# Routing by batches of token tiles, one multiply behind the up projection, one token group at the start

### What is the reference?

```python
qkv = jax.nn.silu(causal_depthwise_conv(jnp.concatenate([q, k, v], axis=-1), conv_w))
...
q = apply_rope(heads(q), pos) * (HEAD_DIM ** -0.5)
...
h = layer_norm(DEEPNORM_ALPHA * x + mix, ln1_g[l], ln1_b[l])
p_group = jax.nn.softmax(jnp.einsum('nd,dg->ng', xt, router_w1).astype(f32) + router_b1.astype(f32), axis=-1)
pg, gsel = lax.top_k(p_group, 1)
...
pe, esel = lax.top_k(jax.nn.softmax(logits2, axis=-1), TOPK_IN_GROUP)
weights = pg * (pe / jnp.sum(pe, axis=-1, keepdims=True))
...
for e in range(N_EXPERTS):
    he = jax.nn.silu(xt @ w_gate[e]) * (xt @ w_up[e])
    y = y + gates[:, e:e + 1] * (he @ w_down[e])
x = layer_norm(DEEPNORM_ALPHA * h + ffn, ln2_g[l], ln2_b[l])
```

### What does the change do?

- Projections: group 0 runs alone, then group 1 and the others in the order of the later groups. The load of the second group's `xT` is issued after all weights. The rotation of a rotary slice comes two units after it instead of one. The sums of squares alternate between banks 7 and 6 (before: halves of bank 7), and the small `ba` projection goes to bank 5.
- Output stage: routing is done in four batches of four tiles. Batches 0 to 2 run inside the loop over tiles, the last behind it. The rows go to fixed regions: groups 0 and 1 share 2048 rows and fill them from both ends, groups 2 and 3 another 2048, and one more row is the padding. So a batch's slots need only the counts so far, and a tile's rows can be stored from the loop step nine later on.
- Experts: the rows of a tile are gathered through indices (`row_u`), two transfers of 128 rows on GpSimd's queue, in place of one plain load on SyncE's. VectorE multiplies the SiLU by the gate factor ahead of the up projection's end (`weighted`), one multiply with the bank follows (`expert`), and the statistics of the second norm come behind it. The up projection of expert `k` waits for `he` of expert `k - 1` instead of `t1`.

```diff
@@ -84,7 +84,7 @@
...
-    C.s_hx = nc.dram_tensor('s_hx', [NTILE * TS, ROW], F32, kind="Internal").ap()
+    C.s_hx = nc.dram_tensor('s_hx', [2 * TOWN + 1, ROW], F32, kind="Internal").ap()
...
@@ -195,8 +200,7 @@
 
...
-    order = [(k, i, tg) for k, i in FIRST_UNITS for tg in (0, 1)]
-    order += [(k, i, tg) for tg in range(2, NTG) for k, i in LATER_UNITS]
+    order = [(k, i, tg) for tg in range(NTG) for k, i in (LATER_UNITS if tg else FIRST_UNITS)]
     return [Unit(k, i, tg, n) for k, i, tg in order]
 
 
...
@@ -305,20 +310,20 @@
             def norm(u):
                 nt, t0 = (2, 16) if u.kind == 'cq' else (4, 0)
...
             for s in range(NU + 10):
                 if s < NU:
                     proj(at(s))
-                if at(s - 1).rope:
-                    if at(s - 1).nr == 0:
+                if at(s - 2).rope:
+                    if at(s - 2).nr == 0:
                         pe.wait_ge(k_prot, 16)
-                    rot(at(s - 1))
+                    rot(at(s - 2))
...
@@ -428,16 +433,14 @@
...
-                if at(s - 1).rope:
-                    rope(at(s - 1))
+                    dve.tensor_copy(out=C.bg[:, u.tg * 4:(u.tg + 1) * 4, :], in_=banks[5][:, 0:32].rearrange("p (t k) -> p t k", t=4))._wait_ge(p_ba, u.tg + 1).then_inc(d_ba, 1)
+                if at(s - 2).rope:
+                    rope(at(s - 2))
                 u = at(s - 11)
-                if u.kind == 'cq' and u.i == 3 and u.tg == 1:
-                    sums(0)
-                if u.kind == 'cq' and u.i == 3 and u.tg:
+                if u.kind == 'cq' and u.i == 3:
                     sums(u.tg)
...
@@ -495,7 +498,6 @@
             load_x(0)
             load_w(4)
             pool.dma_start(out=prot[:], in_=C.d_prot).then_inc(k_prot, 16)
-            load_x(1)
             for h in range(4):
                 for i in (4 + h, 16 + h, 8 + h):
                     if i != 4:
@@ -505,6 +507,7 @@
                 load_w(i)
...
+            load_x(1)
             load_x(2)
...
-                if 3 <= b < 3 + NTILE:
-                    sp.dma_start(out=C.s_hx[(b - 3) * TS:(b - 2) * TS, :].rearrange("(a p) k -> p a k", p=128), in_=C.d_pad.unsqueeze(1).to_broadcast([128, 2, ROW])).then_inc(k_pad, 16)
+                if b > 1:
+                    n = b - 2
+                    sp.dma_start(out=C.s_hx[n * TS:(n + 1) * TS, :].rearrange("(a p) k -> p a k", p=128), in_=C.d_pad.unsqueeze(1).to_broadcast([128, 2, ROW])).then_inc(k_pad, 16)
+                if b == 2:
+                    sp.dma_start(out=C.s_hx[2 * TOWN:2 * TOWN + 1, :], in_=C.d_pad[0:1, :]).then_inc(k_pad, 16)
...
+NB = 4
...
@@ -1302,13 +1321,31 @@
             def logits(t):
                 pe.wait_ge(o_f0, t + 1)
                 pe.wait_ge(o_f1, t + 1)
...
+            def ranks(b):
+
+                bk, oh4 = banks[6 + b % 2], ohb[:, 4 * b:4 * b + 4, :].rearrange("p t g -> p (t g)")
+                pe.wait_ge(r_v, RV * b + 9)
+                pe.matmul(bk[:, 128:144], lhsT=tri[:], rhs=oh4, start=True, stop=False)
+                pe.matmul(bk[:, 128:144].rearrange("p (t g) -> p t g", g=4), lhsT=ones[:], rhs=seen[:, b, :].unsqueeze(1).to_broadcast([128, 4, 4]), start=False, stop=False)
+                for s in range(1, 4):
+                    ins = pe.matmul(bk[:, 128 + 4 * s:144], lhsT=ones[:], rhs=oh4[:, 0:16 - 4 * s], start=False, stop=(s == 3))
+                ins.then_inc(r_rk, 1)
 
             for s in range(NT + 3):
                 if s == 2:
...
+                if s % 4 == 0 and s >= 8:
+                    ranks(s // 4 - 2)
...
+            ranks(NB - 1)
+            pe.wait_ge(r_v, RV * (NB - 1) + 11)
+            pe.matmul(banks[0][:, 0:4], lhsT=ones[:], rhs=seen[:, NB, :], start=True, stop=True).then_inc(r_rk, 1)
 
...
@@ -1383,7 +1413,7 @@
                     down(k - 1)
                 if k < NK:
                     if k:
-                        pe.wait_ge(e_t1, k)
+                        pe.wait_ge(e_he, k)
                     first(k, 2048, banks[5]).then_inc(e_up, 1)
                     if i + 1 < NTILE and e:
                         (turn_x, turn_gates, spread_gates)[e - 1](i + 1)
...
@@ -1495,9 +1531,67 @@
...
+            def groups(b):
...
+                dve.tensor_tensor(out=LG[:, T4, :], in0=banks[6 + b % 2][:, 0:80].rearrange("p (t k) -> p t k", k=20), in1=rb[:].unsqueeze(1).to_broadcast([128, 4, 20]),
...
+                only_first(T4, v + 4, oh)
...
+                dve.tensor_tensor(out=seen[:, b + 1, :], in0=seen[:, b, :], in1=part4[:, b, :], op=ALU.add)._wait_ge(r_v, v + 10).then_inc(r_v, 1)
...
+            def best(b):
...
+                dve.tensor_tensor(out=es16[:, T4, :, :], in0=LG[:, T4, 4:20].rearrange("p t (g x) -> p t g x", g=4), in1=oh[:, T4, :].unsqueeze(3).to_broadcast([128, 4, 4, 4]), op=ALU.mult).then_inc(r_v, 1)
...
+                only_first(T4, v + 16, o1)
...
+            def second(b):
...
+                only_first(T4, v + 23, o2)
...
+            def slots(b):
...
+                dve.tensor_tensor(out=hx[:, T4, D:D + 4], in0=pe4[:, T4, :], in1=b4(ps[:, T4]), op=ALU.mult)._wait_ge(r_v, v + 33).then_inc(r_gate, 1)
...
+                dve.tensor_tensor(out=sl[:, T4, :], in0=banks[6 + b % 2][:, 128:144].rearrange("p (t g) -> p t g", g=4), in1=sign.unsqueeze(1).to_broadcast([128, 4, 4]), op=ALU.mult).then_inc(r_v, 1)
...
@@ -1505,79 +1599,69 @@
...
-            dve.tensor_tensor(out=sl[:], in0=banks[7][:, 0:64].rearrange("p (t g) -> p t g", g=4), in1=starts[:].unsqueeze(1).to_broadcast([128, NT, 4]), op=ALU.add)._wait_ge(r_v, 38).then_inc(r_v, 1)
...
-            dve.tensor_copy(out=slot_u[:], in_=slot[:])._wait_ge(r_v, 41).then_inc(r_slot, 1)
...
+                if s >= 7 and s % 4 == 3:
+                    groups((s - 7) // 4)
+                    best((s - 7) // 4)
+                if s >= 8 and s % 4 == 0:
+                    second((s - 8) // 4)
+                    slots((s - 8) // 4)
+            groups(NB - 1)
+            best(NB - 1)
+            second(NB - 1)
+            slots(NB - 1)
...
-            dve.tensor_copy(out=wix_u[:], in_=wix[:])._wait_ge(r_v, 44).then_inc(r_wix, 1)
...
-            def expert(k):
...
+            dve.tensor_copy(out=wix_u[:], in_=wix[:])._wait_ge(r_v, v + 9).then_inc(r_wix, 1)
...
+            dve.tensor_scalar(out=row_u[:], in0=rowi[:], scalar1=float(PADROW), scalar2=None, op0=ALU.add)._wait_ge(r_v, v + 24).then_inc(r_row, 1)
...
+            def weighted(k):
...
-                dve.tensor_tensor(out=t1[k % 2][:], in0=banks[5][:], in1=sg[k % 2][:], op=ALU.mult)._wait_ge(e_up, k + 1).then_inc(e_t1, 1)
...
+                                  in1=gbs[i % 2][:, e, :].unsqueeze(1).to_broadcast([128, 2, TS]), op=ALU.mult)._wait_ge(e_sg, k + 1).then_inc(e_t1, 1)
+            def expert(k):
...
-                                  in1=gbs[i % 2][:, e, :].unsqueeze(1).to_broadcast([128, 2, TS]), op=ALU.mult)._wait_ge(e_t1, k + 1).then_inc(e_he, 1)
...
+                dve.tensor_tensor(out=he[k % 2][:], in0=banks[5][:], in1=t1[k % 2][:], op=ALU.mult)._wait_ge(e_up, k + 1).then_inc(e_he, 1)
...
+            def second_sum(i):
                 dve.wait_ge(e_dn, NX * (i + 1))
...
+            def second_norm(i):
...
@@ -1590,38 +1674,57 @@
 
             for k in range(NK + NX):
                 i, e = k // NX, k % NX
+                if k < NK:
+                    weighted(k)
+                if e == 0 and i:
+                    second_sum(i - 1)
+                if k < NK:
+                    expert(k)
                 if e == 0 and i:
                     second_norm(i - 1)
-                if k < NK:
-                    expert(k)
                 if e == 1 and i:
                     shift2(i - 1)
 
...
+            def scatter(t):
+                if t == 0:
+                    pool.wait_ge(o_tok, 1)
+                if t % 4 == 0:
+                    pool.wait_ge(r_gate, t // 4 + 1)
+                    pool.wait_ge(r_slot, t // 4 + 1)
+                pool.indirect_dma_start(out=C.s_hx, out_offset=bass.IndirectOffsetOnAxis(ap=slot_u[:, t:t + 1], axis=0), in_=hx[:, t, :], in_offset=None).then_inc(h_out, 16)
+
             pool.wait_ge(o_c, 80)
             for t in range(NT):
                 R = hx[:, t, 0:D]
                 pool.tensor_tensor(out=R, in0=R, in1=g1[:], op=ALU.mult)._wait_ge(o_nrm, t + 1).then_inc(o_g, 1)
                 pool.tensor_tensor(out=R, in0=R, in1=b1[:], op=ALU.add)._wait_ge(o_g, t + 1).then_inc(o_b, 1)
+                if t >= 9:
+                    scatter(t - 9)
 
             def weights(k):
                 if k >= NW:
                     pool.wait_ge(e_dn, k - NW + 1)
                 pool.indirect_dma_start(out=W[k % NW][:], out_offset=None, in_=C.s_we, in_offset=bass.IndirectOffsetOnAxis(ap=wix_u[:, k // NX, k % NX:k % NX + 1], axis=0)).then_inc(w_in[k % NW], 16)
 
-            pool.wait_ge(o_b, NT)
-            pool.wait_ge(o_tok, 1)
-            pool.wait_ge(r_gate, 1)
-            pool.wait_ge(r_slot, 1)
```

(83 more changed lines are left out.)

154 lines of the change are left out of this document (81 added, 73 removed).

### What does the profiler show before the change?

The page is one execution under the profiler, slowest core; times in us unless marked ns, Lnnn a source line. Parts: engine busy times, 40 slices in busy tenths (PEclk is TensorE's granted clock), DMA queues, the critical chain, the costliest instruction groups (busy, mean ns, idle before and its releaser), DMA issues. The chain is left out here.

```text
span 1571.4 us, 30670 instructions; the slowest of 8 cores (1547.7 to 1571.4 us)
## 1 busy us (share of the span) xinstructions
PE 1202.6 (77%) x10636; PEld 826.1 (53%) x10636; DVE 916.4 (58%) x1510; ACT 778.6 (50%) x1502; POOL 805.0 (51%) x768
## 2 busy tenths in 40 slices
PE   2877888988854787888888888859950888888881
PEld 1334444443433666676767677736740656656560
DVE  1854867776755666777777777737840143443432
ACT  1533445444433666777777777733310344444431
POOL 4744555555652444454555555527744044655645
PEclk9999999999985999999999999989955789999996
DMA  9913233221114655555577544332219848778740
GB/s 145 175 34 73 69 68 75 48 59 39 35 42 99 108 97 121 116 138 114 105 133 141 123 89 91 67 105 81 94 41 320 321 154 321 274 281 300 269 191 25
DMA packets 70339, 203.53 MB, mean 130 GB/s; under 512 B 8224, under 2 KB 34080, under 8 KB 63792
## 3 DMA queue, kind: packets, MB, share of 16 engines
q0 software_dynamic: 20192, 129.33, 33.0%
q1 hardware_dynamic: 50000, 72.23, 15.8%
HBM read 215.25 MB, written 69.43 MB: 181 GB/s over the span
## 5 line engine op out<-in xcount | busy, mean ns | idle before, releaser
L392 DVE SCALAR_TENSOR_TENSOR acc<-raw,cw,acc 128x512 f32<-128x512 f32 (+1 forms) x288 | 258.1, 899 | 134.3 <-ACT acc L344 103.5
L950 ACT ACTIVATE PT<-bank 128x512 bf16<-128x512 f32 x288 | 171.7, 596 | 61.5 <-PE bank L828 49.7
L268 PE MATMUL bank<-xT,wsl 128*128 128x512 bf16 (+1 forms) x768 | 170.5, 371 | 29.2 <-DMA wsl<-w_sl 20.0
L1356 PE MATMUL bank<-exT,W 128*128 128x256 bf16 x1408 | 173.4, 280 | 0.0
L1356 PEld LDWEIGHTS bank<-exT,W 128*128 128x128 bf16 x1408 | 140.5, 101 | 33.5 <-issue 6.8
L1568 DVE TENSOR_TENSOR t<-bank,sg 128x512 f32<-128x512 f32 x44 | 30.0, 681 | 216.9 <-PE bank L1356 216.9
L1009 DVE CAST Bk<-bank 128x512 bf16<-128x512 f32 x128 | 88.1, 688 | 78.8 <-PE bank L730 78.7
L823 PE MATMUL bank<-qT,kT 128*128 128x256 bf16 x576 | 111.3, 275 | 26.9 <-ACT PT L950 25.4
L268 PEld LDWEIGHTS bank<-xT,wsl 128*128 128x128 bf16 x768 | 76.3, 103 | 102.9 <-issue 51.8
L1368 PE MATMUL bank<-W,he 128*128 128x512 bf16 x352 | 96.2, 422 | 41.5 <-DVE he L1572 41.5
L840 PE MATMUL bank<-V,PT 128*128 128x129 bf16 x1152 | 114.1, 222 | 14.1 <-issue 6.4
(11 more groups left out here) (269 smaller groups left out, 2859.5 us busy)
## 6 DMA issues: line engine op xcount, KB each, us to landing
s_we<-w_e POOLq DMA_DIRECT2D x16, 1536.0 KB, 13.0
s_hx<-c_pad SPq DMA_DIRECT2D x11, 1032.0 KB, 8.9
hin<-s_hx SPq DMA_DIRECT2D x11, 1032.0 KB, 16.7
xT<-xT POOLq DMA_DIRECT2D x8, 1024.0 KB, 12.1
GR<-s_gr SPq DMA_DIRECT2D x32, 256.0 KB, 9.4
xt<-x_own SPq DMA_DIRECT2D x16, 512.0 KB, 3.5
wsl<-w_sl POOLq DMA_DIRECT2D x20, 256.0 KB, 38.1
s_kn<-qc SPq DMA_DIRECT2D x32, 128.0 KB, 2.7
```

The costliest lines, as they stand in the source:

```text
L268: ins = pe.matmul(bk[:, 0:n], lhsT=wsl[slice_of(u)][:, c, :], rhs=x[:, c, t0:t0 + n], start=(c == 0), stop=(c == 7))
L392: ins = dve.scalar_tensor_tensor(out=acc[m][:, 0:w], in0=raw[m][:, k:k + w], scalar=cw[:, comp_of(u), k:k + 1], in1=acc[m][:, 0:w], op0=AL ...
L950: act.activation(out=PT[u % 3][:], in_=S[:], func=AF.Exp, scale=SCALE)._wait_ge(t_sc, u + 1).then_inc(t_ex, 1)
L1356: ins = pe.matmul(bk[:, jc * 256:(jc + 1) * 256], lhsT=W[k % NW][:, w0:w0 + 128], rhs=xT[k // NX % 2][:, c, :], start=(c == 0), stop=(c == 7))
```

### How fast was the old version?

| what | value |
|---|---|
| median of 3 runs | 1572.26 us |
| profiled execution, its time | 1572.95 us |
| its span on the slowest core (core 0) | 1571.4 us |
| fastest core's span | 1547.7 us |
| mean granted TensorE clock, core 0 | 0.906 |
| busy: TensorE, VectorE, ScalarE, GpSimd | 77%, 58%, 50%, 51% |
| HBM read, written | 215.25 MB, 69.43 MB |

### What did the forecast say?

The prediction took TensorE to bound the experts and GpSimd's multiplies to delay VectorE's small operations in the loop. It summed 1572 - 14 - 29 + 18 - 30 + 5 = 1522 us, range 1488 to 1556.

### Faster or slower?

New time over old: 0.955, so faster.

The changed kernel takes 1500.61 us (median of 5 runs) where the kernel before takes 1569.4 us (5 runs on the same chips): 0.955 of the time, 95% interval 0.952 to 0.958. The profiled execution took 1493.3 us, with a span of 1491.7 us on its slowest core (core 6) and 1467.3 us on the fastest. Medians are over all runs; ratios leave out runs in which one half of the chip ran visibly slower.

A forecast was written before the change was run, and what follows sets the result against it.

The forecast's parts named there:

- Projections: Projections: no 8.4 us TensorE wait for the second group's xT, and VectorE no longer starves from 80 to 160 us; 14 us less.
- Output loop: Loop over tiles: some 20 tiny VectorE operations a burst wait for GpSimd, six bursts at 3 us net; 18 us more.
- Gap behind the loop: From first routed-row store to first cast, 47 us: twelve of sixteen stores move earlier, rows fetched behind one weight tile; 29 us less.
- Experts: Experts, TensorE bound: most of its 41.5 us wait for he goes, 30 us less; closer transfers keep 5 us.
- The charge of 5 us for transfers that run closer together: Experts: GpSimd's two gathers a tile find room, but transfers running closer together may keep a few us; 5 us more.
- The strongest way to the other side: Output loop: 110 small routing operations each wait for a whole GpSimd operation; loop 80 to 100 us longer, kernel near 1590 us.

### Why was the prediction right in its direction and range, and where its terms missed?

The kernel got 4.5% faster (ratio 0.955, 0.952 to 0.958; 1500.61 against 1569.4 us), because of two things. In the experts, VectorE's statistics of the last tile no longer stand in front of the product that TensorE needs at a tile's start; in the projections, the first two token groups no longer alternate and the sums of squares have two banks. Run alone, VectorE's new order in the experts gave 37 us and the new projections gave 39 us. The routing by batches, run alone, gave nothing (ratio 1.0025, 0.998 to 1.007). The forecast was 1522 us with 1488 to 1556 as its range. That it came within 21 us is partly luck: the terms for projections and experts were too small by 28 and 14 us, and the one for the output loop too small by 12 us the other way.

**Projections, forecast 14 us less, measured 42 (433.3 to 391.1 us).** This is the term that missed most. The forecast had both mechanisms of the first two groups: the early wait for the second group's input, and token units strung together so that VectorE starves. It sized them too low: the two groups take 103.3 us instead of 129.7, so 26 us (TensorE's busy time in them fell by 10 us, the rest was waiting). How much the order, the later load and the rotation's place have of it was not separated. It then priced nothing in the six later groups, which got 14 us shorter. There TensorE waited 4.7 us a group until VectorE had copied the last group's sums out of the one bank, and the unit behind took 3.2 to 3.6 us instead of 1.89. With two banks as the only change these groups got 8 us shorter: not by the full 23.6 us of the wait, since TensorE's waits for the rotary slice grew from 19.5 to 37.2 us in its place. In the full change, where the rotation also comes a unit later, they gain 14; the difference is put down to the rotation, which was not run alone. A wait in TensorE's own list was there to be read in the kernel before; the forecast looked at the order of units only.

**Output loop, forecast 18 us more, measured 30 (118.5 to 148.5 us).** The forecast charged 3 us net for each of six bursts of small operations; the loop paid 5. That VectorE's small operations last as long as GpSimd's beside them was right, the size was not. A 128x4 add takes 0.16 us when GpSimd is idle and 2.29 us when GpSimd multiplies, and it ends with GpSimd's operation. The Trainium skill, SBUF — State Buffer, section "SBUF: two separate sides", says that VectorE and GpSimd share one pair of ports, held whole by whichever came first, and that a VectorE operation with two inputs in SBUF contends for it with a GpSimd operation that reads SBUF. The durations of this add, which has both inputs in SBUF, agree. What the forecast left out is TensorE. Its rank matmuls stand in line ahead of the next tile's work, so it waited 15.5 us in three batches, with a lower clock behind (0.81 over the loop against 0.89). With the rank matmuls moved to the end of the loop step, the loop still took 140 us: about 8 us came from their place, and 22 us from VectorE's burst. How these 22 divide between the waits for GpSimd and the plain length of 39 small operations a batch was not separated by a run. The trace sizes both in VectorE's own time: ten operations of the three batches took 1.8 to 2.3 us instead of about 0.2, which is 20 us, and the other 107 took about 19 us together. Against this the norm's own 128x1 operation, which had waited for GpSimd in most tiles before, took 8 us less (20.9 us in 16 tiles before, 12.6 after).

**Gap behind the loop, forecast 29 us less, measured 32 (67.0 to 35.3 us).** Right: only the last four stores, one weight tile and the two gathers are still issued between the routing and the first cast, which waits 22.2 us instead of 53.0.

**Experts, forecast 25 us less (30 gained, 5 given back), measured 39 (312.3 to 273.2 us).** The forecast took 30 of the 41.5 us that TensorE waited for `he`, the product that VectorE hands to the down projection; the reading was right, and the wait fell to 5.2 us. The step that failed is the price of that wait: the forecast counted TensorE's waiting and nothing behind it. Behind eight of the ten waits of 3.3 us at a tile's border, eight matmuls ran at the lower granted level, 3.4 to 3.6 us instead of 1.89. TensorE's busy time fell by 14 us (270.8 to 256.6), on top of the 36 us of waiting. The granted clock over the experts rose from 0.92 to 0.97 with the change. The Trainium skill, TensorE: Matmul & The Clock Gate, section "Part 1: The HAM clock gate", says that the engine's clock is at 1.2 or 2.4 GHz depending on how busy it has been; the two durations, 3.57 and 1.89 us, differ by nearly that factor of two and agree. Moving the statistics as the only change gave 33 of the 39 us, so the border was the cost, and the second multiply behind the up projection, paid 44 times, was worth only about 6 us. The charge of 5 us for transfers that run closer together was too small: TensorE now waits 7.8 us for weights and 3.4 us for the casts and copies of a tile's rows, 11 us against none before.

**The strongest way to the other side, 80 to 100 us more in the loop,** did not come: a burst is blocked only while GpSimd still has tiles to multiply. GpSimd runs dry, because it depends on the norm that the burst holds back (behind the first burst it stood idle for 8.7 us), and the rest runs at 0.2 us an operation. Of 117 operations in the loop ten were blocked.

### What carries over to other kernels?

A short wait of the engine that paces a stage, repeated at every tile border, can cost more than its idle time: count also the work behind it that runs at the lower clock, and look for what stands ahead of the awaited operation in the other engine's line. Work moved from a gap into a loop is free only where the engine that does it has room in one step, not on average, and where nothing else stands in line behind its result; here 32 us taken from a gap came back as 30 us in the loop. Before changing an order, read the list of waits of the engine that paces the stage: a 4.7 us wait for a bank stood there once a group.

### What did the hardware show unexpectedly?

- Removing one wait of 23.6 us (TensorE's for the bank of the sums) shortened the six later groups by 8 us, as the waits for the rotary slice grew by 17.7 us: in this pipeline slack moves from one wait to the next.
- Ten waits of the same length, 3.33 to 3.37 us, in the same place of the tile were followed by matmuls at the lower level eight times (3.4 to 3.6 us for eight) and at the upper level twice (1.89 us).
- The same 16-element cast took 0.175 us behind the loop and 2.23 us inside it, beside a GpSimd multiply, while a 128x512 `BATCH_NORM_STATS2` took its usual 0.64 us beside the same multiply.
